# Loading and splitting two of the four gate-weight chunks during the expert gather instead of after it

## The edit

Gate chunks 3 and 4 (`C_GATE + 2`, `C_GATE + 3`) exchange their places, so that chunk 3's raw data goes where a query chunk was, and chunk 4's where an output-projection chunk and a query part were. SP loads chunk 2 right behind chunk 1 at the end of the mixer stage, and chunk 3 behind the two small transfers at the start of the expert stage; only chunk 4 is loaded after the last row. Chunks 2 and 3 are split whole, inside the gather, at slot 10 of head 7 and slot 5 of head 8. Only chunk 4 is split in halves in the tail.

```diff
-    gate = ((("H", 0), t[5]), (("H", 1), ("L", 0)), (("H", 2), own_span), (t[3], ("L", 1)))
+    gate = ((("H", 0), t[5]), (("H", 1), ("L", 0)), (t[3], ("L", 1)), (("H", 2), own_span))
...
-    HALVED = C_GATE + 1
+    HALVED = C_GATE + 3
...
-            for n in range(C_WQ + 5, C_GATE + 1):
+            for n in range(C_WQ + 5, C_GATE + 2):
                 W.load(sp, n)
...
-        SPLIT = {(PH - 3, 13): C_PLE, (PH - 2, 4): C_GATE}
+        SPLIT = {(PH - 3, 13): C_PLE, (PH - 2, 4): C_GATE, (PH - 2, 9): C_GATE + 1, (PH - 1, 4): C_GATE + 2}
...
             sp.dma_start(g_ple[:], a["g_pleT"]).then_inc(m["g_ple_in"], 16)
+            W.load(sp, C_GATE + 2)
             sp.wait_ge(row_in[LAST % RING], 16 * (LAST // RING + 1))
-            for n in range(C_GATE + 1, C_END):
+            for n in range(W.HALVED, C_END):
                 W.load(sp, n)
...
-            W.hi_half(act, C_GATE + 1, 0)
-            W.hi_half(act, C_GATE + 1, 1)
             for half in range(2):
                 cols = slice(half * BANK, (half + 1) * BANK)
                 A(squares[:, cols], x1[:, cols], ACT.Square, accum_out=norm[:, 1, half:half + 1]).then_inc(m["summed"], 1)
-            for n in (C_GATE + 2, C_GATE + 3):
+            for n in range(W.HALVED, C_END):
                 for half in range(2):
                     W.hi_half(act, n, half)
...
-            W.lo_half(dve, C_GATE + 1, 0)
-            W.lo_half(dve, C_GATE + 1, 1)
             dve.wait_ge(m["summed"], 2)
             inverse_rms(1, 2)
-            for n in (C_GATE + 2, C_GATE + 3):
+            for n in range(W.HALVED, C_END):
                 for half in range(2):
                     W.lo_half(dve, n, half)
...
-                if c == 0:
-                    W.wait_lo(pe, C_GATE)
+                if C_GATE + c < W.HALVED:
+                    W.wait_lo(pe, C_GATE + c)
                 else:
                     W.wait_lo_half(pe, C_GATE + c, ks.start // 4)
```

## The program it belongs to

```
h = rms_norm(x);  x = x + mixers(h) @ w_out              # gated linear attention and dilated attention
x = x + peer(rms_norm(x), w_peer_q, sub_keys, u, v)      # 8 heads, top 16 of 16384 experts each
    # a = x . u[expert];  act = gelu(a) * gate;  out = sum over 128 experts of act * v[expert]
gate = sigmoid(rms_norm(x) @ w_ple_gate)                 # 1024 x 1024 weights
x = x + (p @ w_ple_proj) * gate                          # p: 256 per-token inputs
out = rms_norm(x) * g_final
```

## Where the time went without the edit

| | us |
|---|---|
| median of three runs | 661.38 |
| profiled execution, its own time | 660.5 |
| its span, slowest core (core 1) | 658.6 |
| spans of the eight cores | 650.9 to 658.6 |
| PE busy | 517.7 (79%) |
| DVE busy | 408.2 (62%) |
| ACT busy | 299.9 (46%) |
| POOL busy | 202.3 (31%) |
| row transfers, packet time as share of the 16 DMA engines' span | 60.0% |

### Profiler output for the unedited kernel

How to read it: one execution, slowest core, us unless ns; L and a number is a source line. 1 busy time by engine, 2 the same in 40 slices (tenths; PEclk the granted TensorE clock), 3 DMA queues, 4 the chain that set the end, 5 groups by cost and what they waited for, 6 DMA issues and landing times.

```text
span 658.6 us, 7159 instructions; the slowest of 8 cores (650.9 to 658.6 us)
## 1 busy us (share of the span) xinstructions
PE 517.7 (79%) x2440; PEld 341.8 (52%) x2440; DVE 408.2 (62%) x910; ACT 299.9 (46%) x646; POOL 202.3 (31%) x154
## 2 busy tenths in 40 slices
PE   7999989999998748759668768677767766966674
PEld 6998989989998714314314324324323322422244
DVE  4964589744333597568458558558558567644377
ACT  5731847533355435435434434443443444534354
POOL 0000023240056533334334434234434334533100
PEclk8999989999998959998997998998997978999998
DMA  8843135510499599999999999999999999999981
GB/s 239 313 143 126 53 135 126 170 65 1 162 317 343 211 309 330 349 337 343 330 321 338 334 342 345 323 347 344 329 346 328 331 337 337 333 346 342 332 303 59
DMA packets 28228, 178.21 MB, mean 271 GB/s; under 512 B 3872, under 2 KB 4512, under 8 KB 8096
## 3 DMA queue, kind: packets, MB, share of 16 engines
q0 software_dynamic: 18432, 134.23, 60.0%
q1 hardware_dynamic: 9616, 43.40, 20.1%
q10 hardware_dynamic: 144, 0.14, 0.1%
HBM read 176.83 MB, written 0.52 MB: 269 GB/s over the span
## 4 chain that ended last, share of the span: by engine, by line
PE 39%; DMA 34%; DVE 15%; ACT 7%; issue 3%; POOL 1%; SPq 0%; DVEq 0%; POOLq 0%; ACTq 0%
DMA x_rows<-in_experts,x_expert 29%; PE ps L1750 12%; PE ps L1009 7%; DVE x_rows L1640 5%; PE ps L1037 4%; PE ps L1228 3%; PE ps L1018 3%; PE ps L1322 2%; DVE w_L L195 2%; DMA m_late_raw<-in_w_chunks 2%; PE ps L1216 1%; DVE big L195 1%; DMA hT_raw<-in_xT 1%; DMA w_L_raw<-in_w_chunks 1%; PE ps L1722 1%
## 5 line engine op out<-in xcount | busy, mean ns | idle before, releaser
L1750 PE MATMUL ps<-x_rows,x_diag 128*128 128x512 f32 x508 | 264.7, 650 | 100.9 <-ACT x_diag L1483 99.3
L1640 DVE CUSTOM_DVE_ANT_0 x_rows<-x_rows,xg 128x1024 f32<-128x1024 f32 x128 | 156.0, 1224 | 137.7 <-DMA x_rows<-in_experts,x_expert 137.3
L1442 POOL DMA_INDIRECT x_rows<-in_experts,x_expert x128 | 150.6, 1177 | 245.5 <-PE ps L1750 234.6
L1750 PEld LDWEIGHTS ps<-x_rows,x_diag 128*128 128x128 f32 x508 | 93.4, 202 | 226.7 <-ACT x_diag L1483 151.1
L1474 ACT ACTIVATE x_acts<-x_dots,s_norm 128x1 f32<-128x1 f32 x128 | 37.7, 294 | 212.8 <-DVE x_dots L1640 212.1
L1009 PE MATMUL ps<-w_H,big 128*128 128x256 f32 x320 | 60.7, 286 | 0.0
L1483 ACT ACTIVATE x_diag<-s_ident,x_weight 128x128 f32<-128x128 f32 x127 | 51.0, 401 | 4.1
L1722 PE MATMUL ps<-big,hT 128*128 128x256 f32 x152 | 52.5, 428 | 0.2 <-issue 0.2
L1009 PEld LDWEIGHTS ps<-w_H,big 128*128 128x128 f32 x320 | 50.7, 191 | 0.4 <-issue 0.3
L1009 PE MATMUL ps<-w_L,big 128*128 128x256 f32 x160 | 45.2, 283 | 0.0
L1477 ACT ACTIVATE x_weight<-x_gate,x_acts 128x1 f32<-128x1 f32 x128 | 37.7, 295 | 4.2
(11 more groups left out here) (320 smaller groups left out, 832.4 us busy)
## 6 DMA issues: line engine op xcount, KB each, us to landing
w_L_raw<-in_w_chunks SPq DMA_DIRECT2D x13, 1024.0 KB, 7.2
big_raw<-in_w_chunks SPq DMA_DIRECT2D x8, 1024.0 KB, 13.4
big_raw<-in_x_before SPq DMA_DIRECT2D x6, 512.0 KB, 3.4
w_H_raw<-in_w_chunks SPq DMA_DIRECT2D x3, 1024.0 KB, 9.3
m_late_raw<-in_w_chunks SPq DMA_DIRECT2D x2, 1024.0 KB, 11.0
x_rows<-in_experts,x_expert POOLq DMA_INDIRECT x128, 13.4
m_k_place_raw<-in_xT SPq DMA_DIRECT2D x3, 512.0 KB, 11.8
hT_raw<-in_xT SPq DMA_DIRECT2D x2, 512.0 KB, 8.4
```

The source lines that it names most:

```text
L1442: nc.gpsimd.indirect_dma_start(rows[i % RING][:], None, a["experts"], bass.IndirectOffsetOnAxis(ap=expert[:, i:i + 1], axis=0))\
L1640: V.tensor_tensor_reduce(out=u, in0=u, in1=xg[:], scale=1.0, scalar=0.0, op0=ALU.mult, op1=ALU.add, accum_out=dots[:, i:i + 1]).then_inc(m ...
L1750: last = mm(ps[:, 4 + half, :], diag[i % DIAG][:], rows[i % RING][:, D + half * BANK:D + (half + 1) * BANK], start=(i == 0), stop=(i == LA ...
```

## Forecast, written ahead of the run

The gather was bound by its bytes at 335 GB/s, the tail by the chunks' arrival and split. On core 1, -2.7 + 0 + 0.4 = -2.3 us gave 659.1 us (0.9965) against the 661.38 median, range 657.8 to 661.8.

## Measured

About level: a run takes 0.33% less time than it did.

The changed kernel takes 659.86 us, the median of 20 executions, and the kernel before 662.00 us on the same chip. In some executions of either kernel one or both dies run some per cent longer at a lower granted clock; such executions are left out of every ratio and of every mean over executions. The ratio is 0.9967, with a 95% interval of 0.9957 to 0.9976. The forecast was 0.9965. The change gains about 2.2 us, so the time and its sign came out as forecast. The prediction's line for "faster", 659.4 of 661.38 or 0.9970, lies inside the interval. None of the three terms came out at its size: the tail gained less on the mean of the cores, the loads cost something, and the splits cost nothing.

The account below looks back on a forecast made before the run.

Parts of the forecast that it names:

- three terms: On core 1: -2.7 us in the tail, 0 for the early loads, +0.4 us for the splits inside the gather.
- The tail: After the last row: 96 gate matmuls without a wait in 12.16 us, gaining 2.7 us on core 1, 3.05 on core 7.
- Chunk 4: Loaded behind the last row, ready by 644.48 us, before PE wants it at 644.8; price 0, at most a few tenths.
- The two loads: Chunks 2 and 3 before and at the gather's start: 6.26 us of full engines, taken as 0 on the slowest core.
- a hole of 7.3 us: Idle DMA time on core 1 before the first row, counted from 224.0 to 231.3 us; 6.26 us of loads fit.
- The sum for core 4: Its idle DMA time before the first rows is 5.2 us, so 1.05 us of the loads would spill.
- part of the hole is lost: Rival at the gather's start: engine start-up or cores slowing each other spills 1 us, net -1.3, 660.1 us; chance 0.10.
- The prices at both ends: Bounds for the early loads: 0 from the idle DMA time as counted, 6.26 us if none of it serves.
- The splits: Splits of chunks 2 and 3 inside the gather: 0.4 us for both, lower bound 0, upper bound 3.1 us.
- The 336 against 343 GB/s: DMA rates in the 33 us from 531 with two splits and the next 33 us without: 0.67 us for two.
- The starved-splits rival: In the gather, POOL's lengthened row issues reach the path: +3.1 us, net +0.4, 661.8 us; chance 0.07.
- The sum: Core 1: -2.7 + 0 + 0.4 = -2.3 us, to 656.3; the slowest core then at 656.3 instead of 658.6.

Follow-up runs that it names:

- the two repeats: The changed kernel run again twice without further change, each against the kernel before on its own chip: ratios 0.9966 and 0.9976.
- the kernel before with filler: The kernel before with three idle matmuls added on PE in the tail and nothing else: ratio 1.0004 to the kernel before.
- the spare loads: The kernel before plus two unused chunk loads, of the change's size and at its early places; late chunks still loaded: ratio 1.0009 to the kernel before.

## Afterwards

### Why the prediction came out right, and which of its steps failed

**The tail: right in kind, size changed twice.** The gate product is one run of 96 matmuls with no wait on a lo half, as said. At full clock it takes 11.75 us, not 12.16: both prices, 6.03 us for 48 matmuls and 3.10 for the first chunk, were a little high for an unbroken run. The two cores of the forecast kept their clock: core 1's tail went from 27.82 to 24.68 us, 3.1 gained for 2.7 forecast, and core 7's from 28.15 to 24.68, 3.5 for 3.05. The surplus of 0.4 is the 12.16 − 11.75 of the product. What the prediction did not foresee is the half clock in the first chunk on two to four of the eight cores, at 1.49 us. Idle matmuls in the gaps removed it on all 24 cores of three traces, so PE's gaps have a part in it; why some cores keep their clock with the same gaps stays open. The mean gain is 2.16 us, 0.5 below the forecast's lower figure.

**Chunk 4: right.** It is split in time. ACT's copies and DVE's subtractions for it on core 6:

```profile
639.50 2.02 ACT L205 ACTIVATE big<-w_H_raw 128x1024 fp32r<-128x1024 f32 x2
641.82 2.36 DVE L210 TENSOR_TENSOR w_H<-w_H_raw,big 128x1024 fp32r<-128x1024 f32 x2
```

The last lo half is there at 641.82 + 2.36 = 644.18; PE needs the chunk for the last 24 matmuls of a run that ends at 650.47, near 647.5. On core 3, at full clock, the last half is there at 643.40 and wanted at 636.44 + 11.75 x 72/96 = 645.25, so 1.9 us of room are left. With one chunk early, two chunks arrive behind the last row and the product is still unbroken.

**The two loads: the step that failed.** The forecast was 0 on the slowest core, by a hole of 7.3 us on core 1. The runs show a spill of 0.6 to 1.0 us on the mean of the cores. The sum for core 4 in the prediction gave 1.05 us. I dismissed it because core 4 was 1.3 us shorter than the slowest core in that one trace. That was the wrong use of a single trace: the order of the cores changes with each execution, and the spill belongs to whichever is slowest. The rival "part of the hole is lost" had this price, by another mechanism. The prices at both ends held: 5.8 us where nothing is idle, and next to nothing for one chunk.

**The splits: too dear by 0.4 us, in fact 0.** The stretch with both takes 70.77 us against 70.76, and 70.66 with the splits taken out of it again. The 336 against 343 GB/s from which I had 0.4 was scatter or the expert selection: after, on core 1, the first of these windows again holds two whole splits (from 545.36 and 561.53) and reads 341, the second, with one at its end (594.59), reads 334. POOL's longer issue is real, and a row stream with several rows queued doesn't feel it. By the rule of the Trainium skill ("SBUF — State Buffer", section "SBUF: two separate sides") POOL can't write the descriptors of its transfer while DVE holds the port pair that the two share. The trace agrees: beside either new split the issue ends 0.81 us after the subtraction (604.17 + 2.63 against 603.70 + 2.29, and 570.60 + 2.57 against 570.07 + 2.29). The starved-splits rival, +3.1 us on the path, did not happen.

**The sum.** By mean stretches it is −2.16 + 0.6 to 1.0 + 0 = −1.2 to −1.6 us. The mean of the eight cores' spans over all executions of the two repeats moved by −1.8 and −1.5 us (±0.4 each), so on that mean little is left over. The metric is the slowest core, and there the three comparisons give −1.6 to −2.3 (0.9976, 0.9967 and 0.9966 of 662). Part of the difference is in the tail before: on the four cores that began their gather last, and of which one is the slowest, it was 27.8 to 28.2 us, on the other four 26.8 to 27.2; after, it goes by the clock instead. With 28.0 in place of 27.51 the sum is −1.7 to −2.1. This rests on few traces and is argued, not tested. The time came out at the forecast partly by luck. A spill that I had left out (+0.6 to 1.0) and a clock that fell (+0.7, the mean tail of 25.35 against 24.68 at full clock) were paid for by the splits (−0.4) and by a product shorter than priced (11.75 for 12.16, −0.4); the rest, up to about half a microsecond, is not placed, and one trace against another scatters by more.

### What to carry to other kernels

Weigh a load by its bytes at the full rate, less the idle time of the transfer engines that it really falls into, and count that idle time on every core. Where the cores' order changes between executions, the narrowest hole counts. Removing a wait also removes what it covered: look at the granted clock in the stretch behind the wait, and if PE has gaps ahead of a long product on the critical path, try short idle matmuls in them. Where the slowest core changes from execution to execution, compare stretches within a core, and the mean of all cores' spans over many executions: it told 0.6 to 1 us apart where the time of the slowest core did not. Of a change in parts, run each part alone: here one early chunk and its split do all that two do for the tail.

### What the runs showed of the hardware

- TensorE's clock fell to 1.2 GHz (granted clock 0.50) inside a busy run that followed gaps of at most 1.5 us (core 6 of the changed kernel), on two to four of the eight cores, with the same program on all of them. 96 matmuls then took 13.24 us instead of 11.75. With idle matmuls in the gaps no core of three traces fell.
- DMA engines that show a share of 0.98 to 1.02 moved 294 GB/s in one stretch of 3 us and 344 in the next (core 6, 228 to 234 us), and 418 to 430 GB/s in the tail. The share alone doesn't give the rate.
- An indirect DMA issue on POOL took 2.63 us beside a 2.29 us DVE subtraction, and 0.98 us without one, with no effect on the 341 GB/s behind it. In the traces of the kernels before and after, 143 issues begin during a whole-chunk subtraction (line 195). Of these 142 end 0.81 us behind its end, whether they began 0.1 or 2.1 us into it. The one left, on core 1 after, began 0.02 us into it and took its usual 0.93 us, and there the subtraction took 2.34 us instead of 2.29.
- A chunk of 1.05 MB issued behind the last row usually doesn't hold PE up by more than 1.8 us, but on 2 of 24 cores with three such chunks one took 11.16 and 12.57 us to land, and PE waited 2.1 and 3.3 us (the kernel before with filler, core 0, and with the spare loads, core 4).
